# Cross-attention memory values formed token-major, in pairs of output tiles, in a one-core decoder layer

## The edit

The value weights are laid out in output tiles of 256 features, so that two chunks together hold one pair of tiles and each half holds 4 contraction tiles of 256 features. For a pair, TensorE takes 128 memory tokens of the activation as the stationary operand and the weights as the moving one: high activation times [high | low weight] (512 columns in two pieces of 256) and low activation times high weight (256 columns). It takes the first two halves of the pair for tokens 0 to 127 and then for tokens 128 to 255, and after that the last two halves in the same way; the two token groups have a PSUM bank each. The result is token-major and `add_cross` writes it straight to `memV`. `v_turned`, `v_out` and `vt` are gone. The order of `high`, `low`, `cross_out` and `add_cross` within a pair follows the new order of releases.

```diff
--- before.py
+++ after.py
@@ -282,7 +282,6 @@
         msq = merged
         memV = part(30480, 2, D)
         pm = part(34576, 2, T)
-        vt = part(34576, 2, T)
         X2 = partr(35088, 20, 2 * T)
         yT = part(45328, KT, T)
         qT = yT
@@ -927,24 +926,32 @@
                 elif j == 8:
                     sumsq(yT, "quarter_sums", 2, "norm_mm", 4)
 
-            def v_turned(j):
-                pe.wait_ge(prod_out, M_MV + j - R_OFF + 1)
-                if j >= 2:
-                    pe.wait_ge(sem("v_out"), j - 1)
-                for s in range(2):
-                    mm = pe.matmul(sm[:, j % 2, s * P:(s + 1) * P], vt[:, j % 2, s * P:(s + 1) * P], cc("ident"),
-                                   start=True, stop=True)
-                mm.then_inc(sem("v_T_mm"), 1)
-
-            for j in range(KT):
-                chunk(M_MV + j, one, X2)
-                if j:
-                    v_turned(j - 1)
+            def memory_values(m, late, s):
+
+                b = bank[:, s, :]
+                if not late:
+                    pe.wait_ge(prod_out, m - R_OFF - 1 + s)
+                for q in range(2 * late, 2 * late + 2):
+                    w = wsplit[(2 * m + q) % 4].rearrange("p l k c -> p l (k c)").rearrange("p l (k c) -> p l k c", c=2 * P)
+                    pe.wait_ge(lo_done, 2 * m + q + 1)
+                    for k in range(4):
+                        pe.matmul(b, X2[:, 4 * q + k, s * P:(s + 1) * P], w[:, :, k, :], start=q == 0 and k == 0,
+                                  stop=False, skip_group_check=True)
+                    for k in range(4):
+                        mm = pe.matmul(b[:, 0:T], X2[:, 4 * q + k, T + s * P:T + (s + 1) * P], w[:, 0, k, :],
+                                       start=False, stop=q == 3 and k == 3, skip_group_check=True)
+                    if s == 1:
+                        mm.then_inc(half_used, 1)
+                if late and s == 0:
+                    mm.then_inc(sem("v_first"), 1)
+
+            for j in range(0, KT, 2):
+                for late in range(2):
+                    for s in range(2):
+                        memory_values(M_MV + j, late, s)
 
             def scores(h):
                 pe.wait_ge(prod_out, M_WQ + 4 * h + 4 - R_OFF)
-                if h == 0:
-                    pe.wait_ge(sem("v_out"), KT)
                 if h >= 2:
                     pe.wait_ge(sem("ma_p"), h - 1)
                 for s in range(2):
@@ -974,8 +981,6 @@
 
             for j in range(KT):
                 chunk(M_WQ + j, one, X1, (10, 12) if j == 0 else None)
-                if j == 0:
-                    v_turned(KT - 1)
                 if j >= 4 and j % 4 == 0:
                     if j >= 8:
                         values(j // 4 - 2)
@@ -1430,11 +1435,6 @@
                     for j in range(4):
                         position(base + j, lambda k, v: i * (4 * k) + v)
 
-            def v_out(j):
-                act.wait_ge(sem("v_T_mm"), j + 1)
-                act.activation(memV[:, :, j * P:(j + 1) * P], sm[:, j % 2, 0:T].rearrange("p (s t) -> p s t", s=2), cp) \
-                   .then_inc(sem("v_out"), 1)
-
             def softmax(h):
                 act.wait_ge(sem("ma_max"), h + 1)
                 if h:
@@ -1453,14 +1453,17 @@
                 act.activation(X2[:, 4 * h:4 * h + 4, 0:T], sm[:, 3:5, :].rearrange("p b (k t) -> p (b k) t", t=T), cp) \
                    .then_inc(sem("ma_o_high"), 1)
 
-            for j in range(KT):
-                position(M_MV + j, one)
-                if j:
-                    v_out(j - 1)
+            for j in range(0, KT, 2):
+                m = M_MV + j
+                high(m + 2, 0, one)
+                high(m + 2, 1, one)
+                act.wait_ge(sem("v_first"), j // 2 + 1)
+                act.activation(cross[:, 0, :], bank[:, 0, T:2 * T], cp).then_inc(sem("cross_out"), 1)
+                high(m + 3, 0, one)
+                cross_out(m + 1, one, 1)
+                high(m + 3, 1, one)
             for j in range(KT):
                 position(M_WQ + j, one)
-                if j == 0:
-                    v_out(KT - 1)
                 if j >= 8 and j % 4 == 0:
                     values_high(j // 4 - 2)
                 elif j >= 4 and j % 4 == 1:
@@ -2269,8 +2272,14 @@
                     scaled_quarter(yT, res, j - 10, "ln_mem_q", "h_ready", j - 5)
                 if 11 <= j < 15:
                     low_quarter(X1, yT, j - 11, "stream_high", 9, "stream_split")
-            for j in range(KT):
-                position(M_MV + j, one, vt[:, j % 2:j % 2 + 1, :])
+            for j in range(0, KT, 2):
+                m = M_MV + j
+                low(m + 2, 0, one)
+                low(m + 2, 1, one)
+                add_cross(memV[:, 0:1, j * P:(j + 2) * P], m - R_OFF - 1, 0)
+                low(m + 3, 0, one)
+                add_cross(memV[:, 1:2, j * P:(j + 2) * P], m - R_OFF, 1)
+                low(m + 3, 1, one)
 
             def loop(base, dst):
                 with dve.Fori(0, 4) as i:
@@ -2391,7 +2400,9 @@
     a["lora_wa"] = np.stack([x["rw_w2"][0], x["rw_a2"][0]], 1)
     a["lora_g"] = x["rw_g2"][0].reshape(2, P, 512).transpose(1, 0, 2)
     a["w_out"], a["w_q"], a["w_o"] = [tiles(x[k][0]) for k in ("w_out", "mem_wq", "mem_wo")]
-    a["w_mk"], a["w_mv"] = tiles(x["mem_wkv"][0][:, :D]), tiles(x["mem_wkv"][0][:, D:])
+    a["w_mk"] = tiles(x["mem_wkv"][0][:, :D])
+    mv = tiles(x["mem_wkv"][0][:, D:], 2 * P)
+    a["w_mv"] = mv.reshape(8, P, 2, 8 * T).transpose(0, 2, 1, 3).reshape(KT, P, 8 * T)
     up = tiles(x["ffn_w_up"][0])
     a["w_up"] = up.reshape(2, FT, P, -1).transpose(1, 0, 2, 3).reshape(2 * FT, P, -1)
     a["w_dn"] = tiles(x["ffn_w_down"][0]).reshape(KT, P, 4, 11 * P).transpose(0, 2, 1, 3).reshape(4 * KT, P, 11 * P)
```

## What the kernel has to compute

```python
def memory_cross_attention(h, mem_n, wq, wkv, wo):
    q = (h @ wq).reshape(bsz, s, 4, 512)
    k, v = jnp.split(mem_n @ wkv, 2, axis=-1)
    k = k.reshape(bsz, m, 4, 512)
    v = v.reshape(bsz, m, 4, 512)
    sc = jnp.einsum('bshd,bmhd->bhsm', q, k) * (512 ** -0.5)
    p = jax.nn.softmax(sc.astype(jnp.float32), axis=-1).astype(v.dtype)
    o = jnp.einsum('bhsm,bmhd->bshd', p, v).reshape(bsz, s, D_MODEL)
    return o @ wo
```

## Baseline

| | |
|---|---|
| device time, median of 3 | 2365.37 us (2363.59 to 2369.96) |
| the profiled execution | 2363.84 us, span 2362.0 us, granted clock 0.983 |
| TensorE matmul / weight load busy | 2244.9 us (95%) / 1970.6 us (83%) |
| VectorE / ScalarE / GpSimd busy | 1551.3 us (66%) / 1157.8 us (49%) / 247.5 us (10%) |
| high part of a half: ScalarE, line 1037 | 788 times, mean 1051 ns |
| low part of a half: VectorE, line 1685 | 788 times, mean 1278 ns |
| wide matmul, line 848, and narrow, line 857 | 4224 each, 1030.0 and 550.7 us busy |
| transposes of the values, line 935 | 64 records, 9.7 us busy, first and last start 1270.0 and 1360.7 us |
| ScalarE copies of the turned values, line 1435 | 16 times, median 373 ns |
| loads of the value weights | 32 of 512 KB, 4.6 us median from issue to landing |

### Its profile

The page is one execution under the profiler, slowest core; times in us unless marked ns, Lnnn a source line. Parts: engine busy times, 40 slices in busy tenths (PEclk is TensorE's granted clock), DMA queues, the critical chain, the costliest instruction groups (busy, mean ns, idle before and its releaser), DMA issues.

```text
span 2362.0 us, 39166 instructions
## 1 busy us (share of the span) xinstructions
PE 2244.9 (95%) x14288; PEld 1970.6 (83%) x14288; DVE 1551.3 (66%) x1862; ACT 1157.8 (49%) x1586; POOL 247.5 (10%) x244
## 2 busy tenths in 40 slices
PE   5999999889999999999989999979999999999996
PEld 4888887778888888888878888858888888888885
DVE  6875657435776666665776444466777777776666
ACT  4442244334555555554444443355655555555553
POOL 0142000000000000004210000220111111111110
PEclk9999999999999999999999999989999999999998
DMA  6543344223555555565545553444555555555563
GB/s 210 185 136 113 121 136 135 94 89 121 175 186 194 186 190 187 189 219 207 170 158 184 174 170 125 139 145 133 186 189 190 185 190 188 185 171 191 185 190 125
DMA packets 115551, 392.55 MB, mean 166 GB/s; under 512 B 12832, under 2 KB 21280, under 8 KB 115072
## 3 DMA queue, kind: packets, MB, share of 16 engines
q1 hardware_dynamic: 115168, 390.06, 50.2%
q10 hardware_dynamic: 288, 1.17, 0.1%
HBM read 389.07 MB, written 2.10 MB: 166 GB/s over the span
## 4 chain that ended last, share of the span: by engine, by line
PE 67%; issue 23%; DVE 6%; POOL 2%; ACT 2%; DMA 0%; POOLq 0%; DVEq 0%; ACTq 0%
PE bank L848 30%; PE bank L857 15%; PE bank L413 8%; PE bank L418 4%; PE sm L451 2%; PE bank L382 1%; DVE part L1685 1%; PE bank L385 1%; POOL part L1616 1%; DVE part L2247 1%; POOL part L1613 1%; ACT part L1037 1%; PE sm L541 1%; PE sm L970 1%; PE sm L952 1%
## 5 line engine op out<-in xcount | busy, mean ns | idle before, releaser
L1685 DVE TENSOR_TENSOR part<-part,part 128x1024 fp32r<-128x1024 f32 (+1 forms) x788 | 1000.6, 1278 | 482.4 <-ACT part L1037 467.7
L1037 ACT ACTIVATE part<-part 128x1024 fp32r<-128x1024 f32 (+1 forms) x788 | 826.7, 1051 | 503.8 <-PE bank L857 298.6
L848 PE MATMUL bank<-part,part 128*128 128x512 f32 x4224 | 1030.0, 394 | 29.7 <-issue 17.3
L848 PEld LDWEIGHTS bank<-part,part 128*128 128x128 f32 x4224 | 775.6, 189 | 181.8 <-issue 23.3
L857 PEld LDWEIGHTS bank<-part,part 128*128 128x128 f32 x4224 | 543.9, 191 | 27.1 <-DVE part L2185 4.4
L857 PE MATMUL bank<-part,part 128*128 128x256 f32 x4224 | 550.7, 282 | 3.9 <-DVE part L2185 3.9
L413 PE MATMUL bank<-part,part 128*128 128x512 f32 (+1 forms) x1120 | 273.1, 392 | 10.3 <-DVE part L1773 8.3
L413 PEld LDWEIGHTS bank<-part,part 128*128 128x128 f32 x1120 | 202.1, 190 | 53.7 <-issue 10.9
L1344 ACT ACTIVATE part<-bank 128x256 f32<-128x256 f32 x236 | 90.1, 382 | 274.5 <-PE bank L848 274.5
L2166 DVE TENSOR_TENSOR part<-bank,part 128x256 f32<-128x256 f32 (+1 forms) x236 | 99.7, 422 | 120.7 <-ACT part L1344 120.7
L418 PEld LDWEIGHTS bank<-part,part 128*128 128x128 f32 x1120 | 146.7, 193 | 9.4 <-issue 3.3
(11 more groups left out here) (301 smaller groups left out, 1360.9 us busy)
## 6 DMA issues: line engine op xcount, KB each, us to landing
part<-in_w_up SPq DMA_DIRECT2D x176, 512.0 KB, 4.5
part<-in_w_g SPq DMA_DIRECT2D x128, 512.0 KB, 4.3
part<-in_w_dn SPq DMA_DIRECT2D x64, 512.0 KB, 3.5
part<-in_w_out SPq DMA_DIRECT2D x32, 512.0 KB, 4.5
part<-in_w_mk SPq DMA_DIRECT2D x32, 512.0 KB, 4.3
part<-in_w_mv SPq DMA_DIRECT2D x32, 512.0 KB, 4.6
part<-in_w_q SPq DMA_DIRECT2D x32, 512.0 KB, 4.1
part<-in_w_o SPq DMA_DIRECT2D x32, 512.0 KB, 4.4
```

What stands on the lines that cost most here:

```text
L848: mm = pe.matmul(dst, w[:, 0, k, :], x[:, k0 + k, :], start=start and k == 0, stop=stop and k == n - 1, skip_group_check=True)
L1037: act.activation(wsplit[(2 * m + h) % 4][:, 0, 0:n, :], raw[:, m % 2, h, 0:n, :], cp) .then_inc(sem("hi_done"), 1)
L1685: tt(w[:, 1, 0:n, :], raw[:, m % 2, h, 0:n, :], w[:, 0, 0:n, :].bitcast(f32), SUB).then_inc(sem("lo_done"), 1)
```

## Forecast, written ahead of the run

TensorE was taken to set the time in the memory-value stage. From 2365.4 us, 7.4 us for the transposes came off and 0.5 us for the two-piece moving operand was added: 2358.5 us, range 2354 to 2364.

## Timing with the edit

Run time stayed within half a per cent, down by 0.32%.

The changed kernel takes 2357.68 us (median of 12 runs, 2354.94 to 2363.26) where the kernel before takes 2365.02 us (12 runs, 2363.59 to 2370.41). The ratio is 0.9968, 95% interval 0.9958 to 0.9978: 7.3 us less. That lies in the range 2354 to 2364 us and 0.8 us under the predicted 2358.5. The gain, 0.31%, is just over the bound of 0.3% that the prediction's chances use, and the interval reaches to both sides of that bound.

The account below looks back on a forecast made before the run.

Parts of the forecast that it names:

- the bound of 0.3%: Whole kernel: chances were faster by over 0.3% 0.46, within 0.3% 0.48, slower 0.06; predicted gain 0.29%.
- the difference of two periods: Memory-value stage: chunk period 6.02 us less the query stage's 5.56 without transposes, 0.46 us times 16, saves 7.4 us.
- The moving operand in two pieces: Value-stage matmuls with high and low weights as separate pieces: 7 ns each would return 1.8 us; 0.5 us was counted.
- The sixteen ScalarE copies: Value stage: sixteen copies of 0.37 us on ScalarE go too, off the path.
- No new wait: Value-stage pair of 11.1 us: halves released unevenly at about 4.2, 5.6, 9.7 and 11.1 us, yet all hand-overs fit.
- The tightest hand-over: Value-stage pair: the sum of the second tokens' bank is ready at about 12.5 us and wanted at 13.9.
- The rival that could have ended slower: Value stage: a missed hand-over, 2 us wait at each of 8 pairs, costs 16 us, giving 2374 us; slower chance 0.06.
- the matmul sizes: Value stage: matrix work stays, 16 matmuls of 512 columns and 16 of 256 per output tile, 32 and 32 per pair.

## Looking back

### Why the prediction was right, and which terms were mis-sized

**The main cause.** The kernel is 7.3 us faster because 32 fp32 transposes left TensorE, which was the limit of the value stage. The row of the kernel before (window, length, PE, PEld, DVE, ACT, POOL busy, clock, DMA share, GB/s) has TensorE busy without a gap:

```profile
1265.00:1365.00 100.00, 100.00 (x602) 88.76 (x601) 47.74 (x51) 44.63 (x67) 0.00 (x0) 1.00 0.54 176
```

Leaving the transposes out of the kernel before, with its order and its ScalarE copies kept, takes its value stage from 6.02 to 5.52 us a chunk and its time to 2357.09 us, against 2365.78 in the runs beside it, ratio 0.9962. Putting as many transposes back into the changed kernel, without copies or waits, brings 6.01 us a chunk and 2365.49 us, ratio 0.9998. Each of the two closes the gap by itself.

**The transposes were priced as the difference of two periods, 0.46 us a chunk, 7.4 us in all: right in kind, a little small.** The measured cost in the kernel before is 0.50 us a chunk, 8.0 us. The prediction took the period without transposes from the query stage behind (5.56 us); the value stage itself, freed of them, runs at 5.52. The kernel before had that number already, in the key stage ahead, which reads the same activation buffer as the value stage where the query stage reads another. Two wide groups six chunks apart:

```profile
1224.01 3.84 PE L848 MATMUL bank<-part,part 128*128 128x512 f32 x16
...
1257.11 3.84 PE L848 MATMUL bank<-part,part 128*128 128x512 f32 x16
```

That is 33.10 us for six chunks, 5.52 each, and 6.02 - 5.52 = 0.50 would have given the 8.0 us. Why the query stage takes 0.04 us more was not tried.

Reading a period and not the transposes' row was the right step: by the row, 0.60 us a pair, the sum would have been 9.6 us. A transpose costs 0.23 us (put back into the changed kernel) to 0.25 us (left out of the kernel before), more than twice a 128-column fp32r matmul of 105 ns. The Trainium skill, FP8 and Floating Point Precision, "TensorE Precision Notes", says that true fp32 takes four passes through the array. The trace agrees in direction, with two records for each fp32 matmul and one for each fp32r matmul, but the number of passes itself isn't seen in it.

**The moving operand in two pieces was to give back 0.5 us: the term failed as a mechanism.** With one contiguous piece of 512 columns in the changed kernel the pair takes the same 11.09 us, so the pieces cost nothing. The rows of the retention values (the part of the mixer ahead with such operands) that suggested 7 ns a matmul compare groups bordering on 128-column matmuls, not a matmul in two pieces with the same matmul in one. Those rows priced the term at 1.8 us; that it was set at 0.5 had no reason, and that 0.5 came near what was found is luck. What is measured is that the changed kernel's chunk, 5.545 us, is 0.025 us longer than the old order's without transposes, 0.4 us over 16 chunks. Whether that is the groups of four or the exchanged operands was not tried. The two misses, 0.6 and 0.1 us, both towards faster, leave the stage 7.6 us shorter where 6.9 were forecast. That the forecast of the whole time, 2358.5 us, is only 0.8 us off says little, as single runs of the changed kernel differ by up to 8.3 us; the periods are the firmer test.

**The sixteen ScalarE copies were held to lie off the path: right.** With all of them kept, 0.41 us each, the kernel before without its transposes is as fast as the changed one (2357.09 and 2357.68 us).

**No new wait was expected, though buffers come free unevenly: right.** The tightest hand-over, the bank of the second token group, was to be ready 12.5 us into a pair and wanted at 13.9, 1.4 us of slack; the trace has 1.24 us. The rival that could have ended slower, 2 us of wait at each of 8 pairs, does not occur: TensorE is busy for 80.00 of 80.00 us of the changed value stage, and the loads of its weights land in 4.3 us in the median, 4.6 before.

**What the pairs are for.** The prediction kept the matmul sizes as given and did not ask why the tiles come in pairs. Token-major with one tile of 128 features at a time, also without transposes, took 2384.37 us, 18.6 us more than before: the same streamed columns, but twice the matmuls and weight loads, with the loads busy for 80.00 of 80.00 us, and 7.26 us a chunk. A 128-column matmul with its load takes 105 ns there, a 256-column one 122 ns. The Trainium skill, TensorE: Matmul & The Clock Gate, "LDWEIGHTS (loading the stationary operand)", gives the time of a load as its columns over 1.2 in ns, which is 107 ns for 128 columns. The 105 ns of a 128-column matmul lies close to it. By that figure alone a chunk of 64 loads would take an estimated 6.8 us; the 7.26 us measured are more. That the loads are what holds the narrow matmuls back is thus likely and not shown: no run left the loads out.

### What to carry to other kernels

When TensorE is the limit, as here, an operand that must end token-major is worth producing so, by making the activation stationary; the transposes' worth is the difference of the stage's period with and without them, not their busy row. Take the reference period from a stage that is as like as there is (here the key stage and not the query stage), over an even number of chunks, as neighbouring chunks take 5.49 and 5.55 us in turn. Keep the moving operand as wide as before when the operands change places (here by pairing output tiles): with half the width there are twice the matmuls and weight loads, and 7.3 us of gain became 18.6 us of loss.

### What the runs showed of the hardware that was not expected

A 512-column and a 256-column fp32r matmul, each with its own weight load, take 345 ns together (5.52 us / 16). The moving operand of 512 fp32r columns may lie in two pieces of 256 at no cost: a pair of tiles takes 11.09 us either way. Going from 256 to 128 columns with a fresh weight load each saves only 17 ns, 122 to 105. Two fp32 transposes of 128 columns add 0.46 to 0.50 us to a busy stream though their row reads 0.60.
